# Segment steps as products of two rounded parts, built by GpSimd in another slot, with a negated row maximum

### What is the reference?

```python
la_cum = jnp.cumsum((dt * a_coef).reshape(b, c, L, g, hg), axis=2)
seg = la_cum[:, :, :, None] - la_cum[:, :, None, :]
decay_ls = jnp.exp(jnp.where(lower, seg, -jnp.inf))
y_diag = jnp.einsum('bclsgh,bcsghp->bclghp', cb[..., None] * decay_ls, xs)
...
scores = jnp.einsum('bqhd,bkhd->bhqk', qblk, k).astype(jnp.float32) * scale
probs = jax.nn.softmax(scores, axis=-1).astype(v.dtype)
```

### What was edited?

The steps become two tensors of rounded parts: VectorE rounds the steps dt * a into a high part and a low part and copies the triangles into the rounded type, three small operations behind la_tab (L818). GpSimd makes four products of 128x512 per group instead of two, in slot 3g+1 behind the halo and ahead of y_scaled, where it made two in slot 3g+2. TensorE's segments are four matmuls on rounded parts, two that add up for each half, instead of two in plain float32. The low part of the steps lies in the memory of gate_mla, the small rounded tables in that of gate_ssm; so the two gate rows are loaded ahead of tile T_GATE + RAW - 1 = 58 instead of 48, and SP waits there for the last group's segments. In the attention the row maximum is written negated, the multiplication behind it goes, and the scale goes into q: into the copy that makes its high part and into the subtraction that makes its low part.

```diff
@@ -459,7 +460,7 @@
         xs = [sb(f"x_weighted{s}", [P, 2, GW]) for s in range(4)]
         x_diag = sb("x_diag", [P, 2, GW])
         decay = sb("decay", [P, 2, HPG, P])
-        steps_to = sb("la_by_column", [P, 2, HPG, P])
+        steps_hi = sb("la_by_column", [P, 2, HPG, P], F32R)
         cb_masked = sb("cb_masked", [P, 2, P])
         states = sb("states", [P, 2, GW])
         z_silu = [sb(f"z_silu{s}", [P, GW]) for s in range(3)]
@@ -490,6 +491,9 @@
         by_dt = [f.rearrange("p (t h) -> p t h", t=TT) for f in flat]
 
         gates = [keep["gate_ssm"], keep["gate_mla"]]
+        steps_lo = nc.alloc_sbuf_tensor_at("la_by_column_lo", [P, 2, HPG, P], F32R, offset=GATE_MLA_AT)
+        la_parts = nc.alloc_sbuf_tensor_at("la_parts", [P, 2, 2 * HEADS], F32R, offset=GATE_SSM_AT)
+        tri_r = nc.alloc_sbuf_tensor_at("triangles_rounded", [P, 2, P], F32R, offset=GATE_SSM_AT + 4 * 4 * HEADS)
 
         def quarter(q):
             return gates[q // 2][:, q % 2 * HALF:(q % 2 + 1) * HALF]
@@ -502,7 +506,7 @@
         gate_sum, gate_done = sem("gate_sum"), keep["gate_done"]
         dt_in, dt_exp, dt_done, suffix_done = sem("dt_in"), sem("dt_exp"), sem("dt_done"), sem("suffix_done")
         w_mm, w_exp, w_done = sem("state_weights_mm"), sem("state_weights_exp"), sem("state_weights_done")
-        step_made, seg_mm, seg_exp = sem("la_by_column_done"), sem("seg_mm"), sem("seg_exp")
+        la_split, step_made, seg_mm, seg_exp = sem("la_parts_done"), sem("la_by_column_done"), sem("seg_mm"), sem("seg_exp")
         cb_mm, cb_done, m_done = sem("cb_mm"), sem("cb_masked_done"), sem("decay_weighted")
         xs_done, xs_used, xd_done, skip_done = sem("x_weighted_done"), sem("x_weighted_used"), sem("x_diag_done"), sem("y_skip_done")
         states_added, state_copied, off_mm, diag_mm = sem("states_added"), sem("state_copied"), sem("off_mm"), sem("diag_mm")
@@ -553,7 +557,8 @@
         @block.sync
         def _(sp):
             for n in range(T_SLOT + SLOT_COUNT[0] + RAW, T_V + RAW - 1):
-                if n == T_GATE - PER_GROUP:
+                if n == T_GATE + RAW - 1:
+                    sp.wait_ge(seg_mm, GROUPS)
                     for b in range(2):
                         at_row = R_GATE + b * D_MODEL
                         sp.dma_start(gates[b][:], ap["rows"][at_row:at_row + D_MODEL].partition_broadcast(P)).then_inc(gate_in, 16)
@@ -607,16 +612,19 @@
                 if g is not None and in_psum(g):
                     for p in range(5, TT):
                         weigh(g, p)
+                g = at(s, 1)
+                if g is not None:
+                    pool.wait_ge(la_split, 2)
+                    if g:
+                        pool.wait_ge(seg_mm, g)
+                    for n, to in enumerate((steps_hi, steps_lo)):
+                        for d in range(2):
+                            last = nc.gpsimd.tensor_tensor(to[:, d], tri[:, d, :].unsqueeze(1).to_broadcast([P, HPG, P]),
+                                                           la_parts[:, n, group_heads(g, d)].bitcast(F32).unsqueeze(2)
+                                                           .to_broadcast([P, HPG, P]), ALU.mult)
+                    last.then_inc(step_made, 1)
                 g = at(s, 2)
                 if g is not None:
-                    pool.wait_ge(dt_done, 1)
-                    if g:
-                        pool.wait_ge(seg_mm, g)
-                    for d in range(2):
-                        last = nc.gpsimd.tensor_tensor(steps_to[:, d], tri[:, d, :].unsqueeze(1).to_broadcast([P, HPG, P]),
-                                                       la_tab[:, 0, group_heads(g, d)].unsqueeze(2).to_broadcast([P, HPG, P]), ALU.mult)
-                    last.then_inc(step_made, 1)
-
                     pool.wait_ge(feat_done, 3 * g + 1)
                     if g >= 2:
                         pool.wait_ge(cb_mm, g - 1)
@@ -817,6 +825,12 @@
                     chained(nc.vector.scalar_tensor_tensor(out=q, in0=q, scalar=2.0, in1=e, op0=ALU.mult, op1=ALU.add))
                     nc.vector.scalar_tensor_tensor(out=la_tab[:], in0=q, scalar=-1.0, in1=wide(a_exp),
                                                    op0=ALU.mult, op1=ALU.mult).then_inc(dt_done, 1)
+                    dve.wait_ge(dt_done, 1)
+                    nc.vector.tensor_copy(tri_r[:], tri[:, 2:4, :])
+                    nc.vector.tensor_copy(la_parts[:, 0, :], la_tab[:, 0, :]).then_inc(la_split, 1)
+                    dve.wait_ge(la_split, 1)
+                    nc.vector.tensor_tensor(la_parts[:, 1, :], la_tab[:, 0, :], la_parts[:, 0, :].bitcast(F32),
+                                            ALU.subtract).then_inc(la_split, 1)
                 else:
 
                     dve.wait_ge(dt_done, 1)
@@ -1105,8 +1119,9 @@
                 pe.wait_ge(step_made, g + 1)
                 pe.wait_ge(tok_done, 3 * g + 1)
                 for d in range(2):
-                    last = pe.matmul(turned[:, d * HALF:(d + 1) * HALF], tri[:, 2 + d, :],
-                                     steps_to[:, d].rearrange("p h c -> p (h c)"), start=True, stop=True)
+                    out = turned[:, d * HALF:(d + 1) * HALF]
+                    pe.matmul(out, tri_r[:, d, :], steps_hi[:, d].rearrange("p h c -> p (h c)"), start=True, stop=False)
+                    last = pe.matmul(out, tri_r[:, d, :], steps_lo[:, d].rearrange("p h c -> p (h c)"), start=False, stop=True)
                 last.then_inc(seg_mm, 1)
 
             def states_mm(g, lo, hi):
@@ -1216,7 +1231,7 @@
         qT = [parts(f"qT{s}", [P, 2 * P]) for s in range(2)]
         probs = sb("probs", [P, 2, SEQ])
         pT = parts("pT", [P, TT, 2 * P])
-        top, shift, den, rden = (sb(f"soft_{n}", [P, A_HEADS]) for n in ("top", "shift", "den", "rden"))
+        shift, den, rden = (sb(f"soft_{n}", [P, A_HEADS]) for n in ("shift", "den", "rden"))
         y_root = sb("y_root", [P, GROUPS])
         ps_s = [keep["wide"], ps("ps_s1", [P, SEQ])]
         ps_pt, ps_k, ps_o = ps("ps_pt", [P, SEQ]), ps("ps_k", [P, HALF]), ps("ps_o", [P, HALF])
@@ -1238,7 +1253,7 @@
         y_turned, y_hi, y_lo, gated = sem("y_turned"), sem("yT_hi_done"), sem("yT_lo_done"), sem("ssm_gated")
         k_mm, k_hi, k_lo = sem("k_mm"), sem("k_hi_done"), sem("k_lo_done")
         qt_mm, qt_hi, qt_lo = sem("q_turned"), sem("qT_hi_done"), sem("qT_lo_done")
-        s_mm, top_done, shift_done, exp_done = sem("scores_mm"), sem("top_done"), sem("shift_done"), sem("probs_done")
+        s_mm, shift_done, exp_done = sem("scores_mm"), sem("shift_done"), sem("probs_done")
         rden_done, normed = sem("rden_done"), sem("probs_normed")
         pt_mm, pt_hi, pt_lo, pv_mm = sem("probs_turned"), sem("pT_hi_done"), sem("pT_lo_done"), sem("pv_mm")
         att_hi, att_lo = sem("attT_hi_done"), sem("attT_lo_done")
@@ -1352,13 +1367,13 @@
                 act.wait_ge(qt_mm, j + 1)
                 if j >= 2:
                     act.wait_ge(s_mm, 2 * j - 2)
-                nc.scalar.activation(qT[j % 2][0][0:QK, :], q_from(), ACT.Copy).then_inc(qt_hi, 1)
+                nc.scalar.activation(qT[j % 2][0][0:QK, :], q_from(), ACT.Copy, scale=SM_SCALE).then_inc(qt_hi, 1)
 
             def exp(h):
                 act.wait_ge(shift_done, h + 1)
                 if h >= 2:
                     act.wait_ge(pt_mm, 2 * h - 2)
-                nc.scalar.activation(probs[:, h % 2, :], ps_s[h % 2][:], ACT.Exp, scale=SM_SCALE, bias=shift[:, h:h + 1],
+                nc.scalar.activation(probs[:, h % 2, :], ps_s[h % 2][:], ACT.Exp, bias=shift[:, h:h + 1],
                                      accum_out=den[:, h:h + 1]).then_inc(exp_done, 1)
 
             def split_p(h):
@@ -1474,13 +1489,12 @@
 
             def split_q(j):
                 dve.wait_ge(qt_hi, j + 1)
-                minus(qT[j % 2][1][0:QK, :], q_from(), qT[j % 2][0][0:QK, :]).then_inc(qt_lo, 1)
+                nc.vector.scalar_tensor_tensor(out=qT[j % 2][1][0:QK, :], in0=q_from(), scalar=SM_SCALE,
+                                               in1=qT[j % 2][0][0:QK, :].bitcast(F32), op0=ALU.mult, op1=ALU.subtract).then_inc(qt_lo, 1)
 
             def maximum(h):
                 dve.wait_ge(s_mm, h + 1)
-                nc.vector.reduce_max(top[:, h:h + 1], ps_s[h % 2][:], AX.X).then_inc(top_done, 1)
-                dve.wait_ge(top_done, h + 1)
-                nc.vector.tensor_scalar(shift[:, h:h + 1], top[:, h:h + 1], -SM_SCALE, None, ALU.mult).then_inc(shift_done, 1)
+                nc.vector.reduce_max(shift[:, h:h + 1], ps_s[h % 2][:], AX.X, negate=True).then_inc(shift_done, 1)
 
             def inverse(h):
                 dve.wait_ge(exp_done, h + 1)
```

More of the change, by code:

```diff
@@ L98 @@
 TILE_BYTES = 4 * KT * P
+GATE_MLA_AT, GATE_SSM_AT = 12320, 69664
 SHARED_AT = 229344 - 16 * TILE_BYTES
```

### What did one profiled run look like?

The page is one execution under the profiler, slowest core; times in us unless marked ns, Lnnn a source line. Parts: engine busy times, 40 slices in busy tenths (PEclk is TensorE's granted clock), DMA queues, the critical chain, the costliest instruction groups (busy, mean ns, idle before and its releaser), DMA issues.

```text
span 762.1 us, 10058 instructions; the slowest of 8 cores (759.3 to 762.1 us)
## 1 busy us (share of the span) xinstructions
PE 731.5 (96%) x3716; PEld 602.6 (79%) x3716; DVE 618.5 (81%) x804; ACT 418.5 (55%) x602; POOL 195.4 (26%) x271
## 2 busy tenths in 40 slices
PE   7999999999999999999999998999899999899996
PEld 6998878788787888878878765887677777678885
DVE  4647988879799797997878977887888778799986
ACT  5644265544535235343253464875676766687973
POOL 1000303308144181451703676300211120000000
PEclk9999999999999999999999999999999999999999
DMA  7914221221212221233122156829324327989990
GB/s 222 255 68 137 83 70 42 70 97 56 81 50 59 101 77 61 77 111 104 58 81 77 56 163 196 256 83 264 131 88 161 121 73 216 308 252 339 328 322 29
DMA packets 29728, 103.35 MB, mean 136 GB/s; under 512 B 4080, under 2 KB 4592, under 8 KB 29552
## 3 DMA queue, kind: packets, MB, share of 16 engines
q1 hardware_dynamic: 28512, 99.56, 40.4%
q0 software_dynamic: 1024, 3.15, 1.6%
q10 hardware_dynamic: 144, 0.00, 0.0%
HBM read 101.12 MB, written 1.57 MB: 135 GB/s over the span
## 4 chain that ended last, share of the span: by engine, by line
PE 74%; DVE 14%; ACT 4%; POOL 3%; issue 3%; DMA 2%; DVEq 0%; ACTq 0%; POOLq 0%
PE proj L217 11%; PE proj L216 11%; PE proj L218 11%; DVE w_lo L206 4%; PE tail_acc L216 3%; PE tail_acc L217 3%; PE tail_acc L218 3%; POOL x_weighted L593 3%; PE turned L1046 2%; PE ps_state L1127 2%; DVE soft_top L1481 2%; PE wide_bank L216 2%; DVE kT_lo L1468 2%; PE turned L1108 2%; PE wide_bank L218 2%
## 5 line engine op out<-in xcount | busy, mean ns | idle before, releaser
L206 DVE TENSOR_TENSOR w_lo<-w_raw,w_hi 128x1024 fp32r<-128x1024 f32 (+1 forms) x117 | 147.5, 1294 | 54.4 <-ACT w_hi L201 53.8
L216 PE MATMUL proj<-hT,w_hi 128*128 128x512 f32 x384 | 156.8, 408 | 0.0
L217 PE MATMUL proj<-hT,w_hi 128*128 128x512 f32 x384 | 151.6, 395 | 0.0
L218 PE MATMUL proj<-hT,w_lo 128*128 128x512 f32 x384 | 151.1, 393 | 0.0
L201 ACT ACTIVATE w_hi<-w_raw 128x1024 fp32r<-128x1024 f32 (+1 forms) x117 | 117.6, 1040 | 56.5 <-PE proj L218 42.4
L788 DVE SCALAR_TENSOR_TENSOR conv_sum<-conv_in,vec,conv_sum 128x1024 f32<-128x1024 f32 x96 | 128.9, 1343 | 3.4
L216 PEld LDWEIGHTS proj<-hT,w_hi 128*128 128x128 f32 x384 | 72.2, 188 | 17.6 <-issue 1.7
L217 PEld LDWEIGHTS proj<-hT,w_hi 128*128 128x128 f32 x384 | 72.3, 188 | 17.2 <-issue 1.7
L218 PEld LDWEIGHTS proj<-hT,w_lo 128*128 128x128 f32 x384 | 72.2, 188 | 16.7
L576 POOL TENSOR_TENSOR conv_in<-conv_in,vec 128x14 f32<-128x14 f32 x48 | 12.2, 254 | 267.3 <-ACT conv_in L683 267.3
L737 ACT ACTIVATE conv_sum<-conv_sum 128x1024 f32<-128x1024 f32 x24 | 25.5, 1062 | 73.1 <-DVE conv_sum L788 73.0
(11 more groups left out here) (384 smaller groups left out, 1729.1 us busy)
## 6 DMA issues: line engine op xcount, KB each, us to landing
w_raw<-in_stream SPq DMA_DIRECT2D x120, 512.0 KB, 4.9
w_raw_ahead<-in_stream SPq DMA_DIRECT2D x49, 512.0 KB, 9.5
n_x<-in_x SPq DMA_DIRECT2D x8, 512.0 KB, 8.4
group_rows<-in_rows POOLq DMA_DIRECT2D x8, 256.0 KB, 4.5
w_raw<-in_stream SPq DMA_DIRECT2D x4, 352.0 KB, 7.3
scratch_y<-y_off POOLq DMA_DIRECT2D x8, 128.0 KB, 3.8
probs<-scratch_y SPq DMA_DIRECT2D x1, 1024.0 KB, 8.6
tail_post_row<-in_rows SPq DMA_DIRECT2D x2, 512.0 KB, 14.7
```

The lines of the kernel that those rows point to most:

```text
L206: self.nc.vector.tensor_tensor(self.lo_of(n)[:, cs], self.raw_of(n)[:, cs], self.hi_of(n)[:, cs].bitcast(F32), ALU.subtract).then_inc(self ...
L216: pe.matmul(out, a[0], b[0], start=start, stop=False)
L217: pe.matmul(out, a[0], b[1], start=False, stop=False)
L218: return pe.matmul(out, a[1], b[0], start=False, stop=stop)
```

### How fast was the old version?

| | us |
|---|---|
| runs of before | 768.14, 768.42, 768.77 (median 768.42) |
| profiled execution | 763.7, clock 0.997 on its slowest core |
| its span, from the first to the last instruction | 762.1 (cores 759.3 to 762.1) |
| TensorE busy | 731.5 (96%) |
| VectorE busy | 618.5 (81%) |
| ScalarE busy | 418.5 (55%) |
| GpSimd busy | 195.4 (26%) |

### What did the forecast say?

TensorE, busy 96% of the span, was taken as the bound. Segments -4.7, collisions +7.8, start +2.7, gate rows 0 and attention -2.4 gave +3.4 us: 768.4 becomes 771.8, 8-in-10 range 763 to 776.6.

### Did it help?

New time over old: 1.0074, so slower.

The changed kernel takes 774.81 us (774.22 to 774.97, 4 runs) against 768.6 us (768.14 to 768.9) for the kernel before in the same series: a ratio of 1.0074 (95% interval 1.0060 to 1.0087), 6.2 us slower. The prediction was 771.8. The profiled executions differ by more, 774.66 against 763.7: the one of after has stretches at a granted clock of 0.81, on core 4 between 498 and 537 us and between 684 and 739 us, where the one of before has none (in the mean 0.986 to 0.989 on the cores after, 0.996 to 0.999 before). Over these stretches, ahead of the maxima and behind the attention, core 4's matmuls fall another 5.1 us behind. The medians are the measure.

The account below looks back on a forecast made before the run.

Parts of the forecast that it names:

- Segments: TensorE's segment products: four matmuls on rounded parts take 0.93 us instead of 1.72; counted for six groups, -4.7 us.
- rival E: Segment products on two rounded parts still take several passes, so the 4.7 us gain is missing: 776.5 us; chance 0.06.
- Collisions at products 5 and 6: GpSimd's steps slow VectorE's convolution by 0.68 us each; TensorE stalls in slots 7, 10, 13, 16, 19, 22: +7.8 us.
- Rival A: GpSimd's collisions delay VectorE but never reach TensorE at products 5 and 6: -6.3 us, 762.1; chance 0.13.
- rival B: Each GpSimd collision costs VectorE only 0.35 us; stalls 2.7, start 1.4: -3.0 us, 765.4; chance 0.14.
- rival D: GpSimd and VectorE hold each other for the whole step: stalls 13.5 instead of 7.8, +10 us, 778.5; chance 0.07.
- The start: Group 0's steps ahead of halo 1 delay VectorE, stalling TensorE at group 1's segments: +2.7 us, bounds 0.8 and 4.
- The sum: All terms together: +3.4 us on the profiled 763.7, so the median 768.4 becomes 771.8.
- Gate rows: Two 512 KB transfers moved from tile 48 to 58 on SP still arrive in time: 0 us, bound 2.
- rival C: The gate rows come late in the drain, and ScalarE's x_tok with them: +2 us, 773.8; chance 0.08.
- Attention: Sixteen 128x1 multiplications of 154 ns between maximum and exponential go: -2.4 us, bounds 0 and 2.5.

Follow-up runs that it names:

- the version with slot 3g: The changed kernel with all four GpSimd steps of groups 1 to 7 in slot 3g, group 0's in slot 2: ratio 0.9943 to the kernel before.

### Why was the prediction right where it was, and where it missed?

- *Segments, -0.79 per group*: 0.76 to 0.80 in all eight groups, and the spacing of 0.23 rules out rival E. The term of -4.7 left out groups 0 and 7, which gained as well; with the 0.8 that y_off took back it should have been -5.4.
- *Collisions at products 5 and 6, +7.8*: +8.9, in the six slots named, with VectorE's additions as the releaser. By slot 1.83, 1.34, 1.79, 1.79, 1.08, 1.08 for 1.7, 1.7, 1.5, 1.5, 0.7, 0.7. Moving the steps took the six gaps away, and half the steps took most of each away, so the cause is shown. Rival A (never reaches TensorE) and rival B (half) are out by the same gaps; rival D would have been 13.5. The prediction left out y_scaled's own collision with the convolution (1.72 in place of 0.73); what that added was not tested by itself.
- *The start, +2.7*: this step failed. I put the stall at group 1's segments, behind C's convolution and b_tok; it came one slot earlier, at ps_own, which waits for VectorE's c_conv_in, and which the prediction didn't look at. The first part of the way was as put (convolution 1 came 4.7 later, 4.4 predicted), but group 1's steps met the rotary operations and not convolution 3, and took 3 us from them. That the size came near all the same (3.4) is luck: another operation lost the time, and another wait of TensorE, with another margin, passed it on.
- *What the sum lacked*: the lower granted clock behind the stall at the start, 1.4 us here. The prediction had no term for it.
- *The sum, +3.4*: the clock (1.4), the products (1.1) and the start (0.7) came on top; the two groups left out of the segments (0.7) and the attention (0.2) took some of it off again. The ledger stands at +5.7 for these two executions, +6.1 with the first 20 us; the medians differ by 6.2.
- *Gate rows, 0*: shown by the move alone, and rival C falls with it.
- *Attention, -2.4*: 2.6 in the trace, 3.3 (2.1 to 4.5) alone.
- By the Trainium skill (SBUF — State Buffer, Who interferes with whom) a VectorE instruction with two inputs in SBUF contends with a GpSimd instruction that reads SBUF, one with at most one such input does so only in the modes that use both ports, and the pair of ports that the two engines share is an exclusive lock. The trace agrees for the small two-input operations in slot 3: 1.03 in place of 0.19, so 0.84 of a step of 1.02 is waited for. It agrees for the additions with one operand in PSUM, 1.79 beside the steps. Operations with one large input in SBUF were hit too, the convolution's first (1.51 in place of 0.81) and a rotary one (1.10 in place of 0.23); whether they ran in such a mode no run here shows. For the convolution 0.66 to 0.70 remains the measured price, and the total went by it.

### What carries over to other kernels?

When work moves to another slot of an engine that is not the bound, look at what its new neighbour reads, not at how idle the engine is: two steps of GpSimd (2 us) per group were free beside VectorE operations on PSUM, and four beside a convolution on SBUF cost the bound 1.1 to 1.8 us per slot, 8.9 in all. Then follow the neighbour to the next place where the bounding engine waits for it, and compare delays with that margin: the same steps, one slot earlier, met margins read as 2.9 to 6.4 us, and from group 2 on they cost TensorE nothing there. And walk the first slots of a pipeline by themselves, wait by wait, since their margins are not those of the steady state.

### What was not expected of the hardware?

- A single wait of TensorE was followed by about 3.4 us at the lower clock level: 2.84 us in slot 4 of the changed kernel (0.57 granted in the mean from 127 to 131 on core 4; on six of the eight cores), 3.01 us ahead of group 0's segments (seven cores), 1.47 us ahead of group 1's segments (three cores), 1.74 us in the version with slot 3g (three cores). It cost 1.4 to 1.6 us more each time. But not every wait did: those of 1.5 to 1.8 ahead of L1142 were followed by it on no core, nor were the 1.56 and the 1.27 at ps_own above, and on core 0 not even the 2.85 in slot 4. What decides is open.
- A GpSimd operation of 128x512 cost a VectorE operation of 128x32 about 0.84 us (0.77 to 0.90 for the four), more than one of 128x1024 (0.68): of the operations on SBUF met here the small ones lost most for their size.
- Cut in halves, the same GpSimd work made TensorE's waits for the products of slots 7, 13 and 16 shorter (0.96 to 1.17 in place of 1.53 to 1.56), and took longer on GpSimd itself (10.9 in place of 7.4 us in slot 2), where TensorE then waited for it.
